# Decoder step: layer-0 convolution taps laid out by way of DRAM, and a rotation table built in one half and mirrored

### What does this kernel compute?

```python
mag, ang = jnp.exp(lr * dt), li * dt              # dt = exp(log_dt), one per group
ab = mag * exp(i * ang)                           # complex, kept as re and im
bb = (ab - 1) / (lr + i * li) * b
bu = einsum('nlgc,gpc->nlgp', u, bb)              # u: RMS-normed x by group
h[t] = ab * h[t - 1] + bu[t]                      # associative_scan over positions
y = real(einsum('nlgp,gcp->nlgc', h, c)) + d_skip * u
...
z = gelu(y); gl = z @ w_glu + b_glu
h = h + gl[..., :D] * sigmoid(gl[..., D:])        # then ConvFFN, gated embedding, layer 1 with attention
```

### What does the change do?

It does six things. (1) The 64 spread DMAs of a half become one DMA that writes KKE to DRAM (the buffer `bias_rows`, used for another thing later) and 8 DMAs that read KT[h] back, each 16 partitions x 8 x 2 KB; all are issued on SP's queue, none on ACT's. (2) `kernels(1)` on ACT waits for the first write to DRAM (`kk_out`) and not for half 0 of KT. (3) EROT counts from the middle chunk: DVE builds entries 32 to 63 in 5 doublings in place of 6, and ACT mirrors them to 0 to 31, the imaginary part negated; entry 0 is copied from PR. (4) The loads of B go ahead of those of C, and the mask's last. (5) ACT copies C after four of the eight squares of x and not ahead of them; PE transposes B ahead of C, and x's first block does not wait for C's copy. (6) POOL clears BD when x has been scaled, ahead of filling DEC.

```diff
             for r, src in enumerate((ssm_b_re, ssm_b_im)):           # now ahead of the C loads
                 sp.dma_start(BN[:, r], ...)
...
+                        sp.wait_ge(sem("kk_ready"), h + 1)
+                        sp.dma_start(bias_rows...[P * TAPS * h:P * TAPS * (h + 1)]..., KKE[:]...).then_inc(sem("kk_out"), 16)
                         sp.wait_ge(sem("uz_made"), len(XG))
-                        sp.wait_ge(sem("kk_ready"), h + 1)
                         if h:
                             sp.wait_ge(sem("v_made"), KC // 2)
+                        sp.wait_ge(sem("kk_out"), 16 * h + 16)
                         for j in range(CH):
-                            for b in range(4):
-                                sp.dma_start(*spread(h, j, b)).then_inc(sem("kt_in%d" % h), 16)
-                    sp.wait_ge(sem("kt_in1"), 16 * CH * 8)
+                            at0 = CG * (KC // 2) * (CH - 1 - j)
+                            sp.dma_start(KT[h][CG * j:CG * j + CG].rearrange("p b i f c -> p b (i f c)"),
+                                         kernel_rows[h][:, :, at0:at0 + CG * (KC // 2) * CH]).then_inc(sem("kt_in%d" % h), 16)
+                    sp.wait_ge(sem("kt_in1"), 16 * CH)
...
             powers(0)
+            pool.wait_ge(sem("x_scaled"), 2 * CH)
+            pool.wait_ge(sem("x_made"), 2 * KC)
+            PIN.memset(BD[:], 0.0).then_inc(sem("bd_zero"), 1)
             chain.link(PIN.tensor_scalar(DEC[:], ...))
-            pool.wait_ge(sem("uz_made"), len(XG))
-            PIN.memset(BD[:], 0.0).then_inc(sem("bd_zero"), 1)
...
             for j in range(CH):                                      # ACT, squares of x
+                if j == CH // 2:
+                    for r in range(2):
+                        act.wait_ge(sem("c_made"), r + 1)
+                        copy(CA[:, r, :, 0, :], ...).then_inc(sem("c_turned"), 1)
...
                 if h:
-                    act.wait_ge(sem("kt_in0"), 16 * CH * 8)
+                    act.wait_ge(sem("kk_out"), 16)
...
+            def mirror(k):
+                act.wait_ge(sem("rot_made"), k + 1)
+                c0 = NB // 2
+                lo, hi = ((1, c0 // 2), (c0 // 2, c0))[k]
+                for r in range(2):
+                    last = copy(EROT[:, r, :, c0 - hi + 1:c0 - lo + 1], EROT[:, r, :, c0 + hi - 1:c0 + lo - 1:-1], scale=1.0 - 2.0 * r)
+                    if k == 0:
+                        copy(EROT[:, r, :, 0:1], PR[:, TURNS + 15 + r, :].unsqueeze(2), scale=1.0 - 2.0 * r)
+                last.then_inc(sem("rot_done"), 1)
...
             kernels(0, SS[:, 1, :])
-            spread_out(0)
             samples(0)
+            mirror(0)
+            mirror(1)
...
-                if f == 2:
-                    spread_out(1)
...
-            for lv in range(6):                                      # DVE
+            for lv in range(5):
...
+                if f == 0:
+                    dve.wait_ge(sem("rot_done"), 2)
```

More of the change, by code:

```diff
@@ L350, in build @@
         XG = [(h, NBL // 2 * h + b, min(6, NBL // 2 - b)) for h in range(2) for b in range(0, NBL // 2, 6)]
-        def spread(h, j, b):
-            return (KT[h][CG * j:CG * j + CG, b].rearrange("p i f c -> p (i f c)"),
-                    KKE[CG * b:CG * b + CG, CH - 1 - j:2 * CH - 1 - j].rearrange("p t f c -> p (t f c)"))
+        TAPS = (2 * CH - 1) * CG * (KC // 2)
+        kernel_rows = [bias_rows.rearrange("h a n -> (h a n)")[P * TAPS * h:P * TAPS * (h + 1)].rearrange(
+            "(b c n) -> c b n", c=CG, n=TAPS) for h in range(2)]
         def by_chunk(row):
@@ L441, in _ @@
                 sp.dma_start(SEL[:], consts[0:2, C_SEL:C_SEL + P]).then_inc(sem("const_in"), 16)
-                sp.dma_start(MSK[:], consts[:, C_MSK:C_MSK + CG]).then_inc(sem("const_in"), 16)
                 sp.dma_start(LAMS[0:32, :], ssm_lam_re[0].rearrange("(q a) s -> q (a s)", a=2)).then_inc(sem("lam_in"), 16)
@@ L447, in _ @@
                              g_mix[0].rearrange("(q a c) -> a q c", a=2, c=CG)).then_inc(sem("g_in"), 16)
+            for r, src in enumerate((ssm_b_re, ssm_b_im)):
+                sp.dma_start(BN[:, r], src[0].rearrange("(q a) s c -> q (a s) c", a=2)).then_inc(sem("b_in"), 16)
             for r, src in enumerate((ssm_c_re, ssm_c_im)):
@@ L452, in _ @@
                                      src[0].rearrange("(t q a) c s -> t a q c s", t=4, a=2)[t, a]).then_inc(sem("c_in"), 16)
-            for r, src in enumerate((ssm_b_re, ssm_b_im)):
-                sp.dma_start(BN[:, r], src[0].rearrange("(q a) s c -> q (a s) c", a=2)).then_inc(sem("b_in"), 16)
+            with nc.allow_non_contiguous_dma(reason="64 small elements"):
+                sp.dma_start(MSK[:], consts[:, C_MSK:C_MSK + CG]).then_inc(sem("mask_in"), 16)
             for at0, src in ((V_GMIX, g_mix), (V_GFFN, g_ffn), (V_GPLE, g_ple)):
@@ L491, in stream @@
                     for h in range(2):
+                        sp.wait_ge(sem("kk_ready"), h + 1)
+                        sp.dma_start(bias_rows.rearrange("h a n -> (h a n)")[P * TAPS * h:P * TAPS * (h + 1)].rearrange("(p n) -> p n", n=TAPS),
+                                     KKE[:].rearrange("p t f c -> p (t f c)")).then_inc(sem("kk_out"), 16)
                         sp.wait_ge(sem("uz_made"), len(XG))
-                        sp.wait_ge(sem("kk_ready"), h + 1)
                         if h:
                             sp.wait_ge(sem("v_made"), KC // 2)
+                        sp.wait_ge(sem("kk_out"), 16 * h + 16)
                         for j in range(CH):
-                            for b in range(4):
-                                sp.dma_start(*spread(h, j, b)).then_inc(sem("kt_in%d" % h), 16)
-                    sp.wait_ge(sem("kt_in1"), 16 * CH * 8)
+                            at0 = CG * (KC // 2) * (CH - 1 - j)
+                            sp.dma_start(KT[h][CG * j:CG * j + CG].rearrange("p b i f c -> p b (i f c)"),
+                                         kernel_rows[h][:, :, at0:at0 + CG * (KC // 2) * CH]).then_inc(sem("kt_in%d" % h), 16)
+                    sp.wait_ge(sem("kt_in1"), 16 * CH)
                     turn(0, False)
@@ L681, in turn @@
                 return tr(out, in_, IDN[0:rows, 0:rows])
-            pe.wait_ge(sem("const_in"), 48)
+            pe.wait_ge(sem("const_in"), 32)
             pe.wait_ge(sem("lam_in"), 48)
@@ L689, in _ @@
             mm(SS[:, 1, :], SEL[:], G2[:], start=True, stop=True).then_inc(sem("g_made"), 1)
+            pe.wait_ge(sem("b_in"), 32)
+            for r in range(2):
+                for c in range(CG):
+                    last = tr(ACC[:, 2 + r, PAIRS * c:PAIRS * c + PAIRS], BN[:, r, :, c], IDN[0:PAIRS, 0:PAIRS])
+            last.then_inc(sem("b_made"), 1)
             pe.wait_ge(sem("c_in"), 256)
@@ L694, in _ @@
                 last.then_inc(sem("c_made"), 1)
[L696 to L700, removed]
             pe.wait_ge(sem("x_in"), 112)
@@ L704, in _ @@
             pe.wait_ge(sem("xs_zero"), 1)
-            pe.wait_ge(sem("c_turned"), 2)
             for m in range(KC):
                 for jh in range(2):
+                    if m == 1:
+                        pe.wait_ge(sem("c_turned"), 2)
                     if m >= 2:
@@ L795, in outputs @@
                 par = f % 2
-                pe.wait_ge(sem("kt_in%d" % (f // 4)), 16 * CH * 8)
+                pe.wait_ge(sem("kt_in%d" % (f // 4)), 16 * CH)
                 if f:
@@ L1264, in _ @@
             act.dma_start(XS[64:NU_, :, :], chunks[64 - NSEQ:64]).then_inc(sem("x_in"), 16)
-            for r in range(2):
-                act.wait_ge(sem("c_made"), r + 1)
-                copy(CA[:, r, :, 0, :], ACC[:, r, :].rearrange("p (q c) -> p q c", c=CG), scale=1.0 - 2.0 * r).then_inc(sem("c_turned"), 1)
             act.wait_ge(sem("g_made"), 1)
@@ L1272, in _ @@
             for j in range(CH):
+                if j == CH // 2:
+                    for r in range(2):
+                        act.wait_ge(sem("c_made"), r + 1)
+                        copy(CA[:, r, :, 0, :], ACC[:, r, :].rearrange("p (q c) -> p q c", c=CG), scale=1.0 - 2.0 * r).then_inc(sem("c_turned"), 1)
                 if j >= 2:
@@ L1897, in _ @@
             link(T(DGV[:], VEC[:, V_D:V_D + KC], VEC[:, V_GMIX:V_GMIX + KC], M_))
-            dve.wait_ge(sem("const_in"), 48)
+            dve.wait_ge(sem("mask_in"), 16)
             T(DG[:], MSK[:].unsqueeze(1).to_broadcast([P, KC, CG]), DGV[:].unsqueeze(2).to_broadcast([P, KC, CG]), M_).then_inc(sem("dg_ready"), 1)
             dve.wait_ge(sem("uz_made"), len(XG))
-            nc.vector.memset(EROT[:, 0, :, 0:1], 1.0)
-            link(nc.vector.memset(EROT[:, 1, :, 0:1], 0.0))
-            for lv in range(6):
+            nc.vector.memset(EROT[:, 0, :, NB // 2:NB // 2 + 1], 1.0)
+            link(nc.vector.memset(EROT[:, 1, :, NB // 2:NB // 2 + 1], 0.0))
+            for lv in range(5):
                 m = 2 ** lv
+                c0 = NB // 2
                 nq = min(PAIRS, 512 // m)
@@ L1910, in _ @@
```

(12 more changed lines are left out.)

### Where does the old version spend its time?

One profiled execution on the slowest core, in us unless ns is written; L12 is line 12 of the kernel. 1 busy time (PEld: TensorE's weight loads), 2 busy tenths in 40 slices (PEclk: granted clock), 3 DMA queues, 4 the chain that ended last, 5 costly groups with the idle time before them and its releaser, 6 DMA issues.

```text
span 1461.7 us, 28804 instructions
## 1 busy us (share of the span) xinstructions
PE 1346.2 (92%) x10956; PEld 1296.4 (89%) x10956; DVE 739.9 (51%) x1310; ACT 441.9 (30%) x942; POOL 778.7 (53%) x669
## 2 busy tenths in 40 slices
PE   2537689999999999999999988899999999999998
PEld 2436579999999999999999965799999999999997
DVE  6875543345555554123467777455555555212263
ACT  2723221133433432100223257323443433210021
POOL 2690046555666665556565554455666655555552
PEclk9969799999999999999999999999999999999999
DMA  5021233322222223332454320222222223332322
GB/s 107 4 59 30 60 93 97 87 73 87 86 86 86 86 86 107 87 91 78 112 125 112 87 85 13 62 79 87 87 86 86 86 86 91 105 86 80 93 87 65
DMA packets 223526, 120.18 MB, mean 82 GB/s; under 512 B 26221, under 2 KB 220608, under 8 KB 223084
## 3 DMA queue, kind: packets, MB, share of 16 engines
q1 hardware_dynamic: 211320, 104.96, 25.4%
q10 hardware_dynamic: 12140, 14.30, 4.5%
HBM read 110.98 MB, written 6.09 MB: 80 GB/s over the span
## 4 chain that ended last, share of the span: by engine, by line
PE 85%; ACT 5%; ACTq 3%; DVE 3%; SPq 2%; issue 1%; DMA 0%; POOL 0%; DVEq 0%
PE ACC L848 56%; PE MI L848 10%; PE SS L848 9%; PE MI L681 4%; ACTq L1343 3%; SPq L451 2%; PE SS L810 1%; PE SS L805 1%; ACT PB L1663 1%; PE SS L1155 1%; PE ACC L681 1%; ACT XN L1219 1%; DVE PB L2206 1%; PE SS L1033 1%; DVE RSTD L2004 0%
## 5 line engine op out<-in xcount | busy, mean ns | idle before, releaser
L628 POOL TENSOR_TENSOR SPL<-RAW,SPL 128x1024 fp32r<-128x1024 f32 (+2 forms) x172 | 449.8, 2615 | 14.4
L848 PE MATMUL ACC<-NH,SPL 128*128 128x272 f32 x2048 | 350.2, 289 | 0.7 <-DVE AL L2065 0.7
L625 POOL TENSOR_TENSOR TIC<-EPSB 128x1 f32<-128x1 f32 x172 | 36.7, 213 | 570.5 <-PE ACC L848 346.2
L848 PEld LDWEIGHTS ACC<-NH,SPL 128*128 128x128 f32 x2048 | 291.4, 189 | 1.8 <-issue 0.9
L848 PE MATMUL ACC<-AH,SPL 128*128 128x272 f32 x1408 | 237.6, 289 | 0.0
L848 PE MATMUL ACC<-NL,SPL 128*128 128x272 f32 x1024 | 211.3, 288 | 0.0
L848 PEld LDWEIGHTS ACC<-AH,SPL 128*128 128x128 f32 x1408 | 198.9, 188 | 0.2
L626 POOL TENSOR_SCALAR SPL<-RAW 128x1024 fp32r<-128x1024 f32 (+2 forms) x172 | 195.2, 1135 | 0.0
L848 PEld LDWEIGHTS ACC<-NL,SPL 128*128 128x128 f32 x1024 | 161.0, 189 | 0.0
L848 PE MATMUL ACC<-AL,SPL 128*128 128x272 f32 x704 | 145.4, 287 | 0.0
L848 PE MATMUL SS<-NH,SPL 128*128 128x272 f32 x704 | 120.7, 288 | 0.0
(11 more groups left out here) (335 smaller groups left out, 1999.6 us busy)
## 6 DMA issues: line engine op xcount, KB each, us to landing
RAW<-in_w_up_dram SPq DMA_DIRECT2D x88, 512.0 KB
RAW<-in_w_down_dram SPq DMA_DIRECT2D x32, 704.0 KB
RAW<-in_w_glu_dram SPq DMA_DIRECT2D x16, 512.0 KB
RAW<-in_w_ple_gate_dram SPq DMA_DIRECT2D x16, 512.0 KB
RAW<-in_w_q_dram SPq DMA_DIRECT2D x16, 256.0 KB
RAW<-in_w_o_dram SPq DMA_DIRECT2D x32, 128.0 KB
KT<-KKE SPq DMA_DIRECT2D x64, 32.0 KB, 2.0
KT<-KKE ACTq DMA_DIRECT2D x64, 32.0 KB, 2.0
```

What stands on the lines that cost most here:

```text
L625: PIN.tensor_tensor(TIC[:], EPSB[:], EPSB[:], ALU.add)
L628: PIN.tensor_tensor(lo, RAW[:, u, 0:kt, :], hi.bitcast(F32), ALU.subtract).then_inc(sem("split_done"), 1)
L848: last = mm(out[:, h, :], SPL[:, u, w, w0 + k, :], x[:, k0 + k, HT * h:HT * h + HT], start=start and k == 0 and n == 0, stop=stop and k == ...
```

### How fast was the old version?

| what | value |
| --- | --- |
| time, median of 3 | 1460.81 us (1457.99 to 1462.72) |
| profiled execution, its own time | 1463.6 us |
| its span | 1461.7 us |
| mean granted TensorE clock | 0.974 |
| PE busy | 1346.2 us, 92% of the span |
| DVE, ACT, POOL busy | 739.9, 441.9, 778.7 us |
| chain that ended last: PE | 85% of the span |
| chain: ACTq L1343, the issues of KT<-KKE | 3% of the span |
| DMA KT<-KKE | 64 on SPq and 64 on ACTq, 32.0 KB each, 2.0 us to land |

### Did it help?

The edit saved 1.5% of the run time.

| what | before | after |
| --- | --- | --- |
| time, median (lowest to highest) | 1461.59 us (1457.99 to 1462.72) | 1440.05 us (1435.94 to 1442.34) |
| ratio of after to before | | 0.9854, 95% interval 0.9825 to 0.9882 |
| profiled execution: own time, span | 1463.6 us, 1461.7 us | 1435.94 us, 1434.0 us |
| granted clock | 0.974 | 0.984 |
| PE busy | 1346.2 us | 1344.4 us |

The change takes 21.5 us off, 1.5%; 35 were forecast. The last two rows say where: nearly all of it lies ahead of the GLU. The profiled execution of the changed kernel is the fastest of its four (the others had spans of 1437.8, 1438.4 and 1440.3 us) and that of the kernel before is slower than its median, so these two differ by 27.7 us where the medians differ by 21.5.

A forecast was written before the change was run, and what follows sets the result against it. The issuing of DMAs on ACT was taken as the bound. outputs(0) 17 us sooner, limited by the taps' transfer, then outputs(4) at 131 to 135 instead of 168.24 gave 33 to 37 us, taken as 35: 1426 us, range 1417 to 1439.

The forecast's parts named there:

- What bounds the stretch: Ahead of the GLU: ACT's DMA issues, 20.7 and 21.9 us, delay small copies PE needs; PE idle 20.8 us.
- The early start: Chain ahead of KKE: later C, earlier squares and BD clearing bring the taps there some 2.5 us sooner, near 80.7.
- The write to DRAM: Taps' new path, first leg: about 5 us for 0.5 MB from KKE to DRAM.
- The rate of the taps: Read back from DRAM: 2.1 MB at about 180 GB/s, 12 us with latency, so outputs(0) starts near 99.
- The first scan: DVE, after the table and ACT's mirroring: starts near 85 and ends near 92 us.
- The table: DVE's table ahead of the first scan: needs DVE until about 84 us, where it took until 97.2.

The follow-up runs named there:

- the new path alone: Kernel before plus only the taps' route through DRAM (one write, 8 reads per half, all on SP's queue); whole table and load order as before: 1447.69 us.
- everything but the new path: Changed kernel with the taps spread as before, 64 DMAs per half on two queues, half issued by ACT: 1457.50 us.

### Why was the prediction too low by 14 us?

**What bounds the stretch: right.** The prediction said that the issuing of DMAs on ACT held back the small copies that PE waits for. With the new path alone the kernel took 1447.7 us, 12.8 less than before; with everything but the new path it took 1457.5, only 3.0 less and 17.5 more than the changed kernel. Freeing ACT of two blocks of issues, 20.7 and 21.9 us, is the main cause of the measured 21.5 us: PE's waits of 20.8 and 17.8 us for ACT behind them fell to 4.95 us and to nothing. The parts together gave 5.8 us more than their sum of 15.7, about as much as the intervals of these times allow by chance; the traces give a reason, as the first scan needs both the free ACT and the table. With the path alone it was DVE's scan that outputs(0) waited for, until 110 us, and with ACT issuing, the mirroring waited behind its issues.

**The early start: right, a little too small.** The copy to KKE was forecast 2.5 us sooner and came 4.4 us sooner (82.36 to 77.93). The write to DRAM was forecast at about 5 us, and the reads of half 0 went out 2.6 us after its issue.

**The rate of the taps: the step that failed.** The prediction took 2.1 MB back from DRAM "at about 180 GB/s, the rate of the loads of x", 12 us for a half. A half took 18.6 and 19.2 us, at 114 and 111 GB/s with the DMA engines 92% busy. The loads of x were the wrong row to take: the largest land in 56 partitions each, and each read of the taps lands in 16. In a kernel that put the same rows into all 128 partitions, in the wrong places but with the same bytes and sizes, a half took 8.2 us at 256 GB/s, outputs(4) started at 131.7 us without a wait, where the forecast had 131 to 135, and the kernel took 1426.7 us; the forecast was 1426. That this agrees so closely is in part luck, as its taps came faster than forecast and outputs(0) waited for the first scan instead. Reading the rows in another order, still into 16 partitions, changed nothing (1441.4 us). So the mechanism was right and this one term of the sum was mis-sized. No run tells the number of partitions from what else goes with it (each partition takes 16 KB of a read in one case, 2 KB in the other). The Trainium skill, "SBUF — State Buffer", section "Door 1: The DMA port swizzle", says that a DMA's bandwidth follows how many of SBUF's 16 ports its partitions reach, and gives 104 GB/s for partitions 0 to 15, which reach four; by that rule, the trace agrees nearly, with 111 to 114 over groups of 16 that move from one read to the next. The kernel before did not show this limit plainly: its DMAs into 16 partitions moved 96 GB/s, but with the engines only 44% busy.

**What followed from it.** In the profiled execution outputs(4) started at 139.6 us, after a wait of 5.3 us, and the GLU 9.7 us later than with all partitions (165.8 against 156.1). That is more than the wait: behind each wait for the taps PE ran at 1.2 GHz (granted clock 0.51 and 0.53), with groups of 1.13 us where 0.66 is usual, and outputs(0) took 7.4 us in place of 4.7. The prediction had no term for this. The clock also accounts for at least part of the spread between executions. The changed kernel's eight executions ran from 1434.6 to 1442.3 us, and the four of the kernel that landed its taps in all partitions from 1425.6 to 1426.9. The three slower profiles of kernels with the new path (rows in another order at 1442.3 us, the whole table at 1444.8, the path alone at 1447.7) all show PE at a granted clock of 0.51 to 0.52 for 10.4 to 10.6 us more while it was working, ahead of `inputs(3)`. For this SP waits before it reads half 1 of the taps, so the reads went out later too; with the rows in another order by 4.8 us, and the GLU started 5.9 us later. Behind the GLU's start the length was 1268.2 to 1268.7 us in five of the six profiles with the new path, slow and fast, and 1265.5 us with the path alone, so the loss does not lie there. What sets the second stretch off stays open: ahead of outputs(0) PE had waited 5.5 to 8.9 us in the three profiles with it and 3.2 to 5.5 us in the three without. That the slower executions of the changed kernel itself lose their 4 to 6 us in this way is likely but not shown, as only its fastest were profiled.

**The first scan: a smaller miss, hidden.** It was forecast from 85 to 92 us and ran from 84.5 to 98.8. The scan took 4.99 us for the pair of instructions where the next one took 1.27, and the steps ahead of it 2.32 and 2.12 where 0.42 is usual; POOL was working on the powers of C until 100 us. The Trainium skill, "SBUF — State Buffer", section "Who interferes with whom", has the vector engine and GpSimd share one pair of SBUF ports as an exclusive lock; by that rule, the trace agrees in kind. The forecast held for outputs(0) all the same (99 against 99.99), but by luck: the taps set its start, and their reads took 6.6 us more than forecast, while the earlier copy and the quicker write gave most of it back. With the faster landing this scan was what outputs(0) waited for, at 98.76.

**The table.** It was taken as needed in time but given no price of its own. Built whole, with all else changed, it moved the median by 1.4 us, inside the intervals, though outputs(0) started 4.2 us later in its profile: a price between nothing and some 5 us, not resolved.

### What carries over to other kernels?

Before pricing a transfer by another one's rate, compare where both land: how many partitions one DMA touches can matter more than its size. A queue that is busy issuing is a cost to everything else its engine does, so look for small copies standing behind issues; but when they are freed, the next waits (here the taps, DVE's scan beside POOL) lie close behind, and a wait of PE can also cost some of the clock after it. Place a re-layout so that each DMA writes all partitions, if the layout allows it; no run here did that with the taps in their right places, so what it would be worth in full is not shown.

### What did the runs show of the hardware?

- Eight reads of 256 KB in rows of 2 KB, into 16 partitions each: 111 to 114 GB/s with the DMA engines 0.91 to 0.92 busy, 10.1 us median to landing. Into 128 partitions: 256 GB/s at 0.77 busy, 4.1 us. The same bytes in the same 2 KB rows kept the engines busy for 17 us in one case and 6.3 in the other, so a high DMA share does not mean that much is moved.
- A write of 480 KB from all partitions to DRAM landed in 2.5 us, and for half 0 the reads of it were issued 0.1 us later; the round trip was not the costly part.
- DVE instructions beside POOL's against the same alone: a pair of scans 4.99 us against 1.27 us, a 128x256 addition 2.32 against 0.42.
- Issuing cost ACT 0.65 and 0.70 us (the two blocks) for each 32 KB DMA, and SP 0.45 us for each of 256 KB, or 0.64 us with the rows read in the other order.
- After waits of 4.5 to 8.9 us for the taps or the scan PE came back at 1.2 GHz (granted clock 0.50 to 0.53) for 4 to 6 us; after waits of 3.2 and 3.9 us it came back at full rate, and fell 1.1 to 1.2 us later (0.55) for about 4 us. In three profiles it fell to 1.2 GHz again for 10.4 to 10.6 us while it was working.
